# Mixer heads, zero fills, expert waits and final sums: five reorderings in a two-block transformer kernel

**Profile.** The page is one execution under the profiler, slowest core; times in us unless marked ns, Lnnn a source line. Parts: engine busy times, 40 slices in busy tenths (PEclk is TensorE's granted clock), DMA queues, the critical chain, the costliest instruction groups (busy, mean ns, idle before and its releaser), DMA issues. The chain is left out here.

```text
span 2764.2 us, 32778 instructions
## 1 busy us (share of the span) xinstructions
PE 2654.3 (96%) x12771; PEld 2185.1 (79%) x12771; DVE 1615.1 (58%) x2366; ACT 855.9 (31%) x1482; POOL 668.5 (24%) x717
## 2 busy tenths in 40 slices
PE   8999999999999999999999999999999899879997
PEld 6888887778778888888888799888888677667774
DVE  5343468898656445655455556554334567667784
ACT  2101126666411001111011245421001135537884
POOL 2111121222222111221112278621111311021210
PEclk9999999999999999999999999999999999989998
DMA  4333333333235444344353400033333363048994
GB/s 125 99 94 98 99 98 102 95 104 107 79 90 160 137 121 140 113 144 146 108 150 117 148 1 1 6 95 99 94 97 99 78 72 58 18 160 293 345 350 175
DMA packets 456268, 325.81 MB, mean 118 GB/s; under 512 B 34369, under 2 KB 420754, under 8 KB 455858
## 3 DMA queue, kind: packets, MB, share of 16 engines
q1 hardware_dynamic: 433992, 282.77, 35.2%
q10 hardware_dynamic: 15498, 32.54, 3.7%
q0 software_dynamic: 6624, 8.41, 0.9%
HBM read 323.06 MB, written 16.32 MB: 123 GB/s over the span
## 5 line engine op out<-in xcount | busy, mean ns | idle before, releaser
L254 PE MATMUL bank<-h_hi,w_hi 128*128 128x512 f32 x1992 | 793.0, 398 | 19.5 <-DVE h_lo L328 6.9
L256 PE MATMUL bank<-h_hi,w_lo 128*128 128x512 f32 x1992 | 778.5, 391 | 0.0
L255 PE MATMUL bank<-h_lo,w_hi 128*128 128x512 f32 x1992 | 778.1, 391 | 0.0
L232 POOL TENSOR_SCALAR w_hi<-w_lo_exact 128x1024 fp32r<-128x1024 f32 x325 | 360.6, 1110 | 1497.3 <-DMA w_lo_exact<-in_ffn_w_gate 391.1
L246 DVE TENSOR_TENSOR w_lo<-w_lo_exact,w_hi 128x1024 fp32r<-128x1024 f32 x369 | 455.3, 1235 | 154.9 <-POOL w_hi L232 138.7
L254 PEld LDWEIGHTS bank<-h_hi,w_hi 128*128 128x128 f32 x1992 | 375.5, 189 | 110.4 <-issue 15.8
L255 PEld LDWEIGHTS bank<-h_lo,w_hi 128*128 128x128 f32 x1992 | 376.0, 189 | 79.5 <-issue 3.4
L256 PEld LDWEIGHTS bank<-h_hi,w_lo 128*128 128x128 f32 x1992 | 375.6, 189 | 79.2
L254 PE MATMUL bank<-g_hi,w_hi 128*128 128x512 f32 x704 | 273.9, 389 | 0.0
L255 PE MATMUL bank<-g_lo,w_hi 128*128 128x512 f32 x704 | 273.9, 389 | 0.0
L256 PE MATMUL bank<-g_hi,w_lo 128*128 128x512 f32 x704 | 273.9, 389 | 0.0
(11 more groups left out here) (490 smaller groups left out, 3836.2 us busy)
## 6 DMA issues: line engine op xcount, KB each, us to landing
w_lo_exact<-in_ffn_w_gate SPq DMA_DIRECT2D x88, 512.0 KB, 3.8
w_lo_exact<-in_ffn_w_up SPq DMA_DIRECT2D x88, 512.0 KB, 3.9
w_lo_exact<-in_ssm_w_in SPq DMA_DIRECT2D x48, 512.0 KB, 4.2
mod_w<-in_w_mod ACTq DMA_DIRECT2D x48, 512.0 KB, 3.8
e_lo_exact<-in_w_gate SPq DMA_DIRECT2D x46, 512.0 KB, 5.6
e_lo_exact<-in_w_up SPq DMA_DIRECT2D x46, 512.0 KB, 7.0
e_lo_exact<-in_w_down SPq DMA_DIRECT2D x46, 512.0 KB, 5.6
w_lo_exact<-in_ffn_w_down SPq DMA_DIRECT2D x32, 512.0 KB, 4.0
```

What stands on the lines that cost most here:

```text
L232: ge.tensor_scalar(k.w_hi[:, u % SLOTS, :], k.raw[:, u % SLOTS, :], 1.0, 0.0, ALU.mult, ALU.add).then_inc(*k.up("w hi", u))
L254: te.matmul(k.bank[bank][:, :], hi, x_hi, start=first, stop=False)
L255: te.matmul(k.bank[bank][:, :], hi, x_lo, start=False, stop=False)
L256: return te.matmul(k.bank[bank][:, :], lo, x_hi, start=False, stop=stop)
```

**Starting point.**

| what | value |
|---|---|
| time, median of 3 runs | 2769.57 us (2767.31 to 2769.95) |
| profiled execution | 2765.49 us, span 2764.2 us |
| TensorE matmul busy | 2654.3 us (96%) |
| VectorE busy | 1615.1 us (58%) |
| ScalarE busy | 855.9 us (31%) |
| GpSimd busy | 668.5 us (24%) |
| mean granted TensorE clock | 0.982 |

**Computes.**

```python
def second_block(x, c, ...):
    mod = silu(c) @ w_mod + b_mod                      # six vectors of shifts, scales and gates
    h = modulate(rms_norm_2(x, norm_mix), shift_m, scale_m)
    x = x + gate_m * hybrid_mixer(h, ...)              # 8 sliding-window heads, a linear recurrence, 4 forgetting heads
    h = modulate(rms_norm_2(x, norm_ffn), shift_f, scale_f)
    x = x + gate_f * hierarchical_moe(h, ...)          # 16 experts, 2 chosen per token
    return rms_norm_2(x, norm_final)

def hierarchical_moe(h, ...):
    ...
    for e in range(16):
        hidden = silu(h @ w_gate[e]) * (h @ w_up[e])
        y = y + combine[..., e:e+1] * (hidden @ w_down[e])
```

**Modification.**

1. GpSimd's zero fills of the mixer's tiles start after the last rest of the mixer's normalised input (h_lo), and the two fills of the key tiles are cut into six each.
2. In a head's step VectorE sums and divides the weights of head s before it takes the rests of head s-1.
3. The zeros under the gathered rows of the first three blocks come from ScalarE, in three operations, and no longer from one GpSimd memset; two of ScalarE's first weight splits move among the row copies, one behind the zeros.
4. TensorE starts the gate and up products of a block when the first half of its rests is there, and waits for the second half at the fifth of eight terms.
5. At the end VectorE sums and gates three token tiles before it scales the first one, and each scaled half is stored by itself.

```diff
--- before.py
+++ after.py
@@ -2149,8 +2149,11 @@
         ge.affine_select(out=k.window[:, :], in_=k.window[:, :], compare_op=ALU.is_ge, fill=NEG, base=base,
                          pattern=[[-sign, 3 * P]], channel_multiplier=sign).then_inc(*k.up("window set", "all"))
     split_pool(k, u0 + 2, u0 + 4)
+    ge.wait_ge(*k.at("h lo", ("mixer", KD - 1)))
     for t in (k.key_hi, k.key_lo):
-        fill_pool(k, t[:, :, :, :].rearrange("p a b (c d) -> p (a b c) d", d=P), 0.0, "zeros set")
+        for a in range(3):
+            for x in range(2):
+                fill_pool(k, t[:, a, x, :].rearrange("p (c d) -> p c d", d=P), 0.0, "zeros set")
     fill_pool(k, k.csp_both[:, :].rearrange("p (c d) -> p c d", d=P), 0.0, "zeros set")
     fill_pool(k, k.sel_f[:, :].unsqueeze(1), 0.0, "zeros set")
     for t in range(3):
@@ -2556,13 +2559,12 @@
         sink = k.sinks[:, swa_head(s):swa_head(s) + 1] if HEADS[s][0] == "swa" else None
         rows.scores_vector(("mix", s), s % 2, banks, 1.0, sink=sink)
         mixer_bias_vector(k, s + 1)
+        rows.sums_vector(("mix", s), s % 2, sink=sink is not None)
+        rows.weights_vector(("mix", s), s % 2)
     if 1 <= s <= len(HEADS):
         before, _, turns = rows_of(k, s - 1)
         for b in range(len(turns)):
             before.turned_vector(("mix", s - 1), s - 1, b, turns[b])
-    if s < len(HEADS):
-        rows.sums_vector(("mix", s), s % 2, sink=sink is not None)
-        rows.weights_vector(("mix", s), s % 2)
 
 
 def y_sums_vector(k, name):
@@ -2705,8 +2707,10 @@
     for tt in range(NT):
         se.dma_start(k.picked[:, 2 * tt:2 * tt + 2, :], k.rows_out[:, :].rearrange("(c t p) d -> t p c d", c=2, t=NT)[tt]).then_inc(*k.up(f"picked {tt}", 0, 16))
     for tt in range(NT):
-        se.wait_ge(*k.at("y final", tt))
-        se.dma_start(k.out[0, span(tt), :], k.picked[:, 2 * tt + 1, :]).then_inc(*k.up("store", "all", 16))
+        for half in range(2):
+            cols = slice(half * T, (half + 1) * T)
+            se.wait_ge(*k.at("y final", (tt, half)))
+            se.dma_start(k.out[0, span(tt), cols], k.picked[:, 2 * tt + 1, cols]).then_inc(*k.up("store", "all", 16))
     se.wait_ge(*k.at("store", "all"))
 
 
@@ -2742,11 +2746,9 @@
     ge.tensor_scalar(k.causal01_r[:, :], k.causal01[:, :], 1.0, 0.0, ALU.mult, ALU.add).then_inc(*k.up("const", "causal r"))
     for m in range(KD):
         ge.tensor_scalar(k.gate_diag[:, m, :], k.ident[:, :], k.mod[:, 40 + m:41 + m], None, ALU.mult).then_inc(*k.up("diagonal", m))
-    ge.wait_ge(*k.at("h turned", (NT - 1, 1)))
-    ge.memset(k.rows[:, :, :], 0.0).then_inc(*k.up("rows set", 0))
     ge.wait_ge(*k.at("placed", "rows"))
     ge.wait_ge(*k.at("h stored", "all"))
-    ge.wait_ge(*k.last("rows set"))
+    ge.wait_ge(*k.at("rows set", 2))
     for b in range(3):
         moe_rows_pool(k, b)
     for n in range(RING, len(UNITS_USED)):
@@ -2804,8 +2806,9 @@
     out = k.bank[UP_GATE_BANKS[b % 2]][:, :].rearrange("p (a c) -> p a c", a=2)
     if b >= 2:
         te.wait_ge(*k.at("expert prod", b - 2))
-    te.wait_ge(*rows_ready(k, b, 1))
     for m in range(KD):
+        if m % 4 == 0:
+            te.wait_ge(*rows_ready(k, b, m // 4))
         n = TURN[b, m // 4 * 2] % RING
         if m % 4 == 0:
             te.wait_ge(*unit_ready(k, b, m // 4 * 2))
@@ -2969,14 +2972,15 @@
         moe_natural_scalar(k, i, 1)
         ae.wait_ge(*k.at("h natural", (i, 1)))
         ae.dma_start(k.rows_in[span(tt), :], k.h_rows[:, tt, :]).then_inc(*k.up("h stored", "all", 16))
-        if i == 0:
-            moe_split_scalar(k, 0, 1)
+        if i < 2:
+            moe_split_scalar(k, 0, 1 + i)
+    for n in range(3):
+        ae.activation(k.rows[:, n, :], k.ones[:, 0:1].broadcast_to([P, D]), ACT.Copy, scale=0.0).then_inc(*k.up("rows set", n))
+    moe_split_scalar(k, 0, 3)
     for name in ("group", "expert"):
         ae.wait_ge(*k.at("choice", (name, "less top")))
         ae.activation(k.e4[:, :, :] if name == "expert" else k.w4[:, :, :], k.e4[:, :, :] if name == "expert" else k.w4[:, :, :], ACT.Exp).then_inc(*k.up("route exp", name))
     ae.preload_act_table(ACT.Silu)
-    moe_split_scalar(k, 0, 2)
-    moe_split_scalar(k, 0, 3)
     for half in range(2):
         ae.wait_ge(*k.at("gate row", half))
         ae.copy(k.gate_row[:, half * T:(half + 1) * T], k.bank[OUT_BANKS[half]][:, :]).then_inc(*k.up("gate natural", half))
@@ -3261,9 +3265,10 @@
         ve.tensor_tensor(a, a, b, ALU.add).then_inc(*k.up("combined", (tt, "pair")))
         ve.wait_ge(*k.last("combined"))
         ve.tensor_tensor(a, a, k.gate_row[:, :], ALU.mult).then_inc(*k.up("combined", (tt, "gate")))
-        if tt:
-            moe_last_vector(k, tt - 1)
-    moe_last_vector(k, NT - 1)
+        if tt >= 2:
+            moe_last_vector(k, tt - 2)
+    for tt in (NT - 2, NT - 1):
+        moe_last_vector(k, tt)
 
 
 def moe_last_vector(k, tt):
@@ -3272,7 +3277,7 @@
     for half in range(2):
         cols = slice(half * T, (half + 1) * T)
         ve.scalar_tensor_tensor(k.picked[:, 2 * tt + 1, cols], k.bank[LAST_BANKS[tt][half]][:, :], k.y_rr[:, tt:tt + 1], k.final_row[:, cols], ALU.mult,
-                                ALU.mult).then_inc(*k.up("y final", tt))
+                                ALU.mult).then_inc(*k.up("y final", (tt, half)))
 
 
 def build(nc, ins, out, values):
```

**Effect.** New time over old: 0.9939, so faster.

| | before | changed |
|---|---|---|
| time, median | 2768.44 us (2764.26 to 2769.95) | 2748.67 us (2746.31 to 2752.11) |
| ratio | | 0.9939, 95% interval 0.9925 to 0.9953 |
| span of the profiled execution | 2764.2 us | 2748.5 us |

A forecast was written before the change was run, and what follows sets the result against it. TensorE, busy nearly throughout, was taken to wait for VectorE, ScalarE or a transfer in the touched stretches. Gains of 3, 3.5, 2.4, 4 and 4 us sum to 17, less 2 for overlap: 2755 us, between 2748 and 2763.

The forecast's parts named there:

- End: Last tiles: sum, gate and scaling of middle tiles leave the last tile's way, its last store is half as long: 4 us gain.
- Half wait: Expert blocks: starting at the first of two rests saves about 0.6 us at some nine places, some taken up: 4 us gain.
- Heads: Mixer heads: dividing first fills VectorE's idle time, about 0.5 us a step in some seven of twelve steps: 3.5 us gain.
- Memset of the gathered rows: Experts, ahead of the gather: without the memset the 2.63 us operation on eight columns falls to about 0.2: 2.4 us gain.
- Zero fills: Mixer start: late fills free the normalisation of about 5 us, the column of sums sees them later: 3 us gain.
- strongest way to the other side: Mixer start: twelve small fills take about twice their share, forget column and weight split 8 us late: 2776 us; slower 0.03.

**Why the prediction was right in its total, and where its steps failed.**

The forecast was 2755 us, 15 us less than before; the kernel took 2748.7 us, and the ratio of 0.9939 (0.9925 to 0.9953) is 17 us less (13 to 21). Direction and range held, the range (2748 to 2763 us) near its lower end. The main cause of the shorter time is that two chains lost VectorE operations ahead of TensorE: at the end, where VectorE's old order put back alone lengthened the way from the last scaled expert rows to the end from 31.0 to 35.8 us, and in the expert blocks, where letting TensorE again wait for both halves of a block's rests lengthened blocks 3 to 20 from 167.1 to 170.6 us and the blocks behind by another 1.0 us. These two, 4.8 and 4.5 us, are shown by undoing them; together they are 9.3 of the 15.7 us between the two traces.

- **End, 4 us forecast:** right. Sum, gate and scaling of a middle tile left the way of the last tile, 3.7 us. The order brings 4.8 us, 1.1 us of it because TensorE's last sums were faster too (2.67 us at a granted clock of 0.72, 3.80 us at 0.50 with the old order); the half stores bring some 0.5 us.
- **Half wait (TensorE starts a block on the first half of its rests), 4 us forecast:** right. TensorE's seven waits for the rests went from 0.8 to 0.2 us each, and a round of three blocks from 29.97 to 29.41 us; that is 3.5 us from block 3 to block 20 and 1.0 us behind it.
- **Heads (VectorE divides before it takes the rests), 3.5 us forecast:** right in the heads, where ten steps take 90.2 us in place of 93.7 (means of six kernels with the new order and two with the old one) and seven of them gain. What the forecast left out is the way behind them, from the last head's maximum to the experts' norm: 66.5 us in place of 64.1. TensorE stands longer in front of the output products, and the clock granted on this way was 0.92 to 0.97 in the six and 0.99 in the two. Of 3.6 us some 1.2 us are left.
- **Memset of the gathered rows, 2.4 us forecast:** the size came (37.1 to 34.8 us from the experts' first normalising operation to the first rest of block 0), the reason only half. With the memset back on GpSimd the same way took 34.4 us: the memset began 0.41 us behind VectorE's small shift of 128x8 integers and did not hold it. In the trace of the kernel before the two began 0.02 us apart and the shift took 2.71 us in place of 0.17. What cost time was the meeting of the two. How often the kernel before meets it was not measured.
- **Zero fills, 3 us forecast as a gain:** this step failed. The late fills do free the normalisation (rests of 0.74 us where one took 3.23), and the forecast let 3 of about 5 us so freed reach TensorE. None did. Twelve small fills beside a busy VectorE took 12.3 us where two took 6.4 (1.0 us a piece, where a sixth of a big fill is 0.53), and VectorE had to wait 3.48 us for the last of them before it could round the column of sums: 27.4 us after the first normalising operation, no earlier than the 27.0 us of the kernel before. TensorE had run ahead and stood for 8.07 us in one piece, and the projection behind that wait ran slower, which the forecast had no term for: at a granted clock of 0.65 to 0.73 in the six kernels with late fills, of 1.00 in the two with early ones. The recurrence's gate products, right behind that projection, came 41.1 to 43.0 us after the first normalising operation in five kernels with late, small fills, 38.7 us in the two with early ones, and 39.7 us with late fills in two pieces. The term was put at -3 us and measured about +3.5 us there, 1.2 us by the later start of the projection and 2.3 us by its slower products. At the experts' first normalising operation 2.3 us are left of it (248.4 us in the changed kernel, 246.1 us with the old fills put back). The prediction had the price of the small fills as its strongest way to the other side, and gave it too little weight.

Where a GpSimd fill or memset met one of these VectorE operations, VectorE was held about as long as GpSimd's instruction ran: 3.23 us beside a fill of 3.18 us, 2.71 us beside a memset of 2.67 us. The Trainium skill, on the page "SBUF — State Buffer" in the section "SBUF: two separate sides", says that VectorE and GpSimd share a port pair as "an **exclusive lock**, not a bandwidth split", that whoever starts first has it for its whole instruction, and that a VectorE operation with two SBUF inputs clashes only with a GpSimd operation that reads SBUF. The traces agree on the length and on the inputs: the fills read a tile of ones and hold the rests, and beside the memset, which reads nothing, the products of two tensors took their usual 0.36 and 1.28 us. They do not bear out the order of starting everywhere: the fill began 0.49 us ahead of the rest that it held, but the held shift began 0.02 us ahead of the memset.

That the total came out near the forecast although the fills and the way behind the heads cost some 9 us more than it allowed (6.5 and 2.4) is partly luck: two stretches became shorter that no part of the change explains. From the gate products to head 1 the kernel before took 53.0 us and the changed one 49.7; the changed kernel with only the old order of the end put back, so with the same code there, took 52.9. From block 0 to block 3 the kernel before took 33.2 us, and the changed one and its six variants 29.6 to 30.7, the one in which TensorE waits for both halves of the rests among them. In a part of both stretches TensorE's products followed each other at about 0.43 us in the kernel before and 0.23 us in the changed one. In the first, some 27 us behind the gate products, the granted clock was 0.59 over 4 us in the kernel before and 0.54 over 3 us in that variant, 1.00 in the changed kernel; TensorE fell 1.7 us behind there, and the rest of the 3.3 us is not traced. For the second, the windows of blocks 1 and 2 show it, first of the kernel before and then of the changed one (granted clock is the third figure from the end):

```profile
2497.58:2519.15 21.57, 20.30 (x90) 16.42 (x90) 17.69 (x21) 16.14 (x23) 2.56 (x3) 0.92 0.80 277
```

```profile
2493.56:2512.94 19.38, 18.68 (x90) 15.27 (x90) 17.51 (x21) 16.15 (x24) 2.57 (x3) 1.00 0.85 308
```

As many products took 20.3 us of busy time at a granted clock of 0.92 and 18.7 us at 1.00. Whether the kernel before has this slow stretch in most of its executions stays open; one trace of it was taken.

**What to carry to other kernels.**

Before work is moved out of an engine's way, look for who waits for it at its new place, and price it there with that place's neighbours: here fills that were free of the normalisation met the weight splits instead, took twice as long in small pieces, and stood in front of a column that everything waited for, while TensorE spent the time so freed in one long stand. Where a consumer needs its operand in halves, let it wait by halves, and let an engine finish all producers of a long chain before it takes up their consumers. A slow small operation beside a large one of another engine may be a meeting of the two that a shift of half a microsecond ends, so look at the starts of both before the work is given to a third engine.

**What the runs showed that was not expected.**

- TensorE's long wait at the start of the mixer cost twice. After the 8.07 us the first dozen products of the next projection followed each other at 0.43 us in place of 0.23, and from its start to the gate products 8.2 us passed, against 5.5 us in the kernel before; the granted clock, which is at 1.2 or 2.4 GHz, was 0.65 of the full one over these 8.1 us. With early fills TensorE's waits came in pieces of 1.3 to 2.5 us, and that projection ran at the full clock.
- Quicker heads came with a lower clock behind them: in the kernel with the new order in the heads and early fills the stretch from the last head's maximum took 67.8 us, the longest of all, and the granted clock was 0.66 in the ten microseconds from 2378 us on.
- The same code ahead of the mixer ended up to 7 us apart in eight traces, with granted clocks of 0.94 to 0.99 in the attention stage from 1600 to 1800 us; up to 2.9 us of the spread stood after the first 45 us already.
